# Layer norm's sums in four column strips, six slabs in spare places, modulation parts and work order moved

**Profile.** How to read it: one execution, slowest core, us unless ns; L and a number is a source line. 1 busy time by engine, 2 the same in 40 slices (tenths; PEclk the granted TensorE clock), 3 DMA queues, 4 the chain that set the end, 5 groups by cost and what they waited for, 6 DMA issues and landing times.

```text
span 1338.7 us, 27292 instructions; the slowest of 8 cores (1327.3 to 1338.7 us)
## 1 busy us (share of the span) xinstructions
PE 1252.6 (94%) x8619; PEld 637.0 (48%) x8756; DVE 947.4 (71%) x1406; ACT 842.7 (63%) x1461; POOL 369.1 (28%) x769
## 2 busy tenths in 40 slices
PE   2889999989999989999999989999999999999997
PEld 1355555555455445455554434455544444444445
DVE  2166977565676799879677867577667569968677
ACT  4578777776303968467685775788760397756464
POOL 4043221113221146445241312211121123425230
PEclk9989999999999999999999999999999999999999
DMA  9859556539999344565433764454478543645453
GB/s 180 167 74 142 95 74 108 82 63 147 169 181 195 64 79 64 80 130 76 64 57 50 169 136 86 70 79 76 65 126 181 96 79 64 95 79 78 74 87 126
DMA packets 112361, 137.49 MB, mean 103 GB/s; under 512 B 27600, under 2 KB 58336, under 8 KB 112224
## 3 DMA queue, kind: packets, MB, share of 16 engines
q0 software_dynamic: 66752, 98.51, 48.5%
q1 hardware_dynamic: 45472, 37.24, 10.3%
HBM read 211.29 MB, written 12.32 MB: 167 GB/s over the span
## 4 chain that ended last, share of the span: by engine, by line
PE 75%; ACT 7%; DMA 7%; issue 6%; DVE 4%; SPq 1%; POOL 0%; DVEq 0%; ACTq 0%; POOLq 0%
PE psb L475 35%; PE psb L798 21%; PE psb L541 7%; PE psb L778 3%; PE psb L740 2%; DMA X<-xT 2%; DMA WX<-w_ada 1%; PE psb L509 1%; DVE TB L1452 1%; DMA V<-UP 1%; PE psb L578 1%; PE psb L629 1%; ACT TB L1109 1%; ACT H L877 1%; DMA yT<-X 1%
## 5 line engine op out<-in xcount | busy, mean ns | idle before, releaser
L798 PE MATMUL psb<-H,WB 128*128 128x512 bf16 (+1 forms) x1883 | 360.7, 348 | 9.8 <-ACT TB L1109 4.7
L475 PE MATMUL psb<-H,WB 128*128 128x512 bf16 (+1 forms) x1778 | 342.3, 349 | 14.8 <-ACT RX L928 6.4
L798 PEld LDWEIGHTS psb<-H,WB 128*128 128x128 bf16 x1920 | 173.1, 98 | 193.0 <-issue 14.4
L475 PEld LDWEIGHTS psb<-H,WB 128*128 128x128 bf16 x1824 | 164.2, 98 | 188.1 <-issue 19.1
L1101 ACT ACTIVATE UPB<-psb 128x512 bf16<-128x512 f32 (+1 forms) x240 | 130.3, 543 | 114.6 <-PE psb L798 111.1
L1452 DVE SCALAR_TENSOR_TENSOR TB<-UPB,PV,TB 128x1024 f32<-128x1024 bf16 (+2 forms) x160 | 142.8, 893 | 60.0 <-ACT TB L1109 56.9
L1109 ACT ACTIVATE TB<-psb,PV 128x512 f32<-128x512 f32 (+1 forms) x240 | 174.4, 729 | 0.7 <-DVE GV L1467 0.6
L1454 DVE SCALAR_TENSOR_TENSOR TB<-UPB,PV,TB 128x1024 f32<-128x1024 bf16 (+2 forms) x160 | 144.0, 900 | 16.7
L852 ACT ACTIVATE SQ<-X 128x512 bf16<-128x512 f32 (+2 forms) x112 | 54.8, 524 | 110.8 <-DVE X L1239 74.6
L475 PE MATMUL psb<-GV,WB 128*128 128x512 bf16 (+1 forms) x626 | 121.3, 346 | 1.1 <-issue 0.3
L1239 DVE SCALAR_TENSOR_TENSOR X<-psb,MOD,X 128x512 f32<-128x512 f32 (+1 forms) x136 | 93.6, 715 | 38.8 <-PE psb L541 33.0
(11 more groups left out here) (170 smaller groups left out, 1769.7 us busy)
## 6 DMA issues: line engine op xcount, KB each, us to landing
WB<-w_in POOLq DMA_DIRECT2D x104, 256.0 KB, 5.3
WB<-w_up POOLq DMA_DIRECT2D x96, 256.0 KB, 4.1
X<-xT SPq DMA_DIRECT2D x48, 256.0 KB, 4.9
WB<-w_dn POOLq DMA_DIRECT2D x48, 256.0 KB, 3.7
WB<-w_ada POOLq DMA_DIRECT2D x32, 256.0 KB, 6.2
yT<-X SPq DMA_DIRECT2D x24, 256.0 KB, 3.3
WB<-w_ro POOLq DMA_DIRECT2D x32, 160.0 KB, 4.4
WX<-w_ada POOLq DMA_DIRECT2D x16, 256.0 KB, 24.2
```

The source lines that it names most:

```text
L475: ins = e.matmul(PSB[b][:, 0:ct.cn], lhsT=wt[:, k, :], rhs=rhs(k, ct), start=(k == 0), stop=(k == kc - 1))
L798: ins = e.matmul(PSB[b][:, 0:ct.cn], lhsT=wt[:, k, :], rhs=hr(k, ct), start=(k == 0), stop=(k == 7))
```

**Old kernel.**

| | before |
|---|---|
| median of 3 runs | 1337.63 us |
| the profiled execution, span | 1340.25 us, 1338.7 us (slowest core; others from 1327.3) |
| busy: PE, DVE, ACT, POOL | 94%, 71%, 63%, 28% |
| chain that ended last: PE, ACT, DMA, issue, DVE | 75%, 7%, 7%, 6%, 4% |
| PE idle, ended by ACT's squares (L852) | 28.0 us, of it 22.6 us in the first 130 us |
| PE idle, ended by a landing slab of w_in | 0.7 us |
| PE idle, ended by V's transfer, before w_conf_out | 3.2 us |
| granted clock of the core | 0.989 |

**Reference program.**

```python
# mod = silu(c) @ w_ada + b_ada -> shift1, scale1, gate1, shift2, scale2, gate2 (8 chunks of 128 each)
h = _rmsnorm(x, g_norm1) * (1 + scale1) + shift1
z = h @ w_in            # D_MODEL 1024 -> 6656
conf_v, conf_g, rnn_x, rnn_gate, mg_a, mg_b = jnp.split(z, IN_SPLITS, axis=-1)
u = conf_v * jax.nn.sigmoid(conf_g)
u, new_conf_buf = _causal_dwconv(conf_buf, u, w_conf_dw, b_conf_dw)      # width 31
u = jax.nn.silu(_layernorm(u, g_conf_ln, b_conf_ln))                     # over 1024 channels
y_a = u @ w_conf_out
xr, new_rconv_buf = _causal_dwconv(rconv_buf, rnn_x, w_rnn_conv, b_rnn_conv)   # width 4
...   # r, ig: block-diagonal gates of xr; a, bx from them
hs, h_last = _linear_scan(a, bx, h0)
y_b = (hs * jax.nn.gelu(rnn_gate)) @ w_rnn_out
x = x + gate1 * ((sigmoid(mg_a) * y_a + sigmoid(mg_b) * y_b) @ w_out)
h = _rmsnorm(x, g_norm2) * (1 + scale2) + shift2
up, new_ffn_buf = _causal_dwconv(ffn_buf, h @ w_up, w_ffn_dw, b_ffn_dw)  # width 3
g, v = jnp.split(up, 2, axis=-1)
x = x + gate2 * ((gelu(g) * v) @ w_down)                                 # D_FF 3072
y = _rmsnorm(x, g_final)
```

**Modification.** The two sums come from one bank: for each pair of groups, four matmuls of 128 x 32 weights (a strip of OB) write four strips of 32 partitions, two with values and two with squares. At the end ScalarE copies the bank to SBUF, two fp32 matmuls in each pass with the constant SEL add the strips and spread them over the partitions, and VectorE makes the mean as well as the variance. Slabs 8 to 13 are loaded into six of WX's places, once w_ada 0 to 5 are used up; what needs UP's memory waits for slab 13. The second loads of WX wait until the fifth chunk of the second tile of x has landed. The parts of w_ada 32 to 39 move from the o steps to the a steps, and 40 to 47 from the a steps to the first eight products with w_down. Both passes get another order of work.

```diff
+NSPARE = 6
...
-ORDERS = [("r0 k0 m0 k1 r1 r2 r3 k2 k3 G0 u0 k4 p0 G1 v0 u1 X0 r4 u2 k5 X1 v1 k6 S0 r5 v2 r6 k7 d0 d1 u3 m1 G2 G3 X2 X3 p1 "
-           "p2 r7 v3 u4 S1 k8 r8 X4 r9 p3 G4 u5 v4 G5 X5 m2 k9 t0 S2 d2 m3 u6 p4 X6 d3 v5 X7 t1 G6 d4 m4 d5 G7 t2 d6 d7 v6 "
-           "u7 t3 S3 m5 d8 d9 m6 G8 v7 p5 t4 G9 p6 d10 p7 d11 S4 d12 t5 m7 d13 d14 d15 t6 a0 t7 X8 a1 X9 L0 a2 a3 l0 l1 a4 "
-           "o0 l2 l3 a5 o1 a6 l4 l5 a7 l6 l7 o2 o3 o4 C0 C1 C2 C3 C4 o5 C5 o6 o7 C6 C7"),
-          ("r0 k0 m0 k1 k2 r1 k3 k4 u0 r2 r3 G0 u1 X0 r4 k5 G1 v0 v1 u2 S0 X1 r5 p0 v2 r6 G2 k6 u3 r7 X2 k7 d0 G3 X3 p1 u4 "
-           "d1 v3 p2 S1 k8 r8 r9 p3 X4 u5 m1 G4 v4 X5 k9 G5 S2 p4 m2 u6 d2 d3 m3 t0 v5 d4 X6 t1 G6 m4 X7 d5 G7 t2 d6 d7 v6 "
-           "t3 S3 d8 d9 m5 u7 G8 v7 G9 d10 p5 t4 d11 m6 S4 d12 d13 t5 p6 m7 d14 d15 p7 t6 a0 X8 a1 t7 X9 L0 o0 a2 l0 a3 a4 "
-           "l1 l2 l3 a5 a6 l4 a7 l5 o1 o2 l6 l7 o3 o4 o5 C0 C1 C2 C3 C4 o6 C5 C6 o7 C7")]
+ORDERS = [("r0 r1 k0 r2 m0 k1 r3 k2 G0 v0 p0 G1 u0 k3 k4 u1 X0 u2 r4 X1 k5 v1 S0 k6 r5 v2 r6 G2 d0 k7 m1 u3 r7 X2 d1 G3 v3 "
+           "p1 X3 S1 r8 u4 p2 k8 r9 X4 u5 G4 v4 G5 X5 m2 p3 S2 t0 k9 p4 d2 u6 m3 p5 d3 X6 v5 t1 G6 d4 m4 X7 d5 G7 t2 d6 d7 "
+           "v6 S3 u7 m5 t3 d8 p6 d9 G8 v7 G9 d10 d11 t4 p7 X8 m6 S4 d12 t5 d13 X9 d14 d15 t6 m7 t7 a0 a1 a2 L0 a3 l0 l1 o0 "
+           "a4 l2 a5 l3 l4 o1 a6 l5 a7 l6 l7 o2 o3 o4 C0 C1 C2 o5 C3 C4 C5 o6 o7 C6 C7"),
+          ("r0 r1 k0 k1 m0 k2 r2 k3 k4 u0 X0 r3 r4 G0 u1 G1 X1 v0 S0 v1 r5 v2 p0 u2 p1 r6 G2 k5 u3 X2 X3 G3 k6 v3 S1 p2 r7 "
+           "u4 d0 k7 k8 G4 d1 r8 p3 X4 u5 m1 v4 G5 r9 t0 m2 X5 k9 S2 p4 m3 u6 d2 d3 X6 v5 G6 d4 t1 m4 X7 d5 G7 d6 t2 d7 v6 "
+           "S3 d8 t3 m5 d9 G8 v7 u7 p5 G9 d10 t4 m6 p6 d11 S4 d12 d13 t5 d14 d15 p7 m7 t6 X8 a0 a1 X9 t7 o0 L0 l0 a2 a3 l1 "
+           "a4 l2 o1 a5 l3 a6 l4 l5 o2 a7 l6 l7 o3 o4 o5 C0 C1 C2 C3 C4 o6 C5 C6 o7 C7")]
...
                                         ins.then_inc(*mm.up("conv", p, i + h))
                     elif what == "st":
                         if i == 0:
-                            bs = bank(mean_a, p)
-                            bq = bank(var_v, "var", p)
-                            held.update((bs, bq))
-                            counts.bank[("sum", p)] = bs
-                            counts.bank[("sumsq", p)] = bq
+                            bs = bank(lsum_a, p)
+                            held.add(bs)
+                            counts.bank[("lsum", p)] = bs
                             w.wait_ge(*idn_in.at())
-                        for g in (2 * i, 2 * i + 1):
-                            w.wait_ge(*conv_a.at(p, g))
-                            ins = e.matmul(PSB[bs][:, 0:ncol], lhsT=OB, rhs=UP[:, g, 0:ncol], start=(g == 0), stop=(g == 31))
-                            if g == 31:
-                                ins.then_inc(*mm.up("sum", p))
-                            w.wait_ge(*sq_a.at("c", p, i))
-                            ins = e.matmul(PSB[bq][:, 0:ncol], lhsT=OB, rhs=SQC[:, i % 2, g % 2, 0:ncol], start=(g == 0), stop=(g == 31))
+                        w.wait_ge(*conv_a.at(p, 2 * i + 1))
+                        w.wait_ge(*sq_a.at("c", p, i))
+                        for q, src in enumerate((UP[:, 2 * i, 0:ncol], UP[:, 2 * i + 1, 0:ncol], SQC[:, i % 2, 0, 0:ncol], SQC[:, i % 2, 1, 0:ncol])):
+                            ins = e.matmul(PSB[bs][32 * q:32 * q + 32, 0:ncol], lhsT=OB[:, 32 * q:32 * q + 32], rhs=src, start=(i == 0), stop=(i == 15))
                         ins.then_inc(*sqmm.up("c", p, i))
                         if i == 15:
-                            held.difference_update((bs, bq))
+                            held.remove(bs)
+                    elif what == "lnstat":
+                        w.wait_ge(*sel_in.at())
+                        w.wait_ge(*lsum_a.at(p))
+                        for which, name in enumerate(("sum", "sumsq")):
+                            b = bank(mean_v if which == 0 else var_v, *((p,) if which == 0 else ("var", p)))
+                            counts.bank[(name, p)] = b
+                            e.matmul(PSB[b][:, 0:ncol], lhsT=SEL[64 * which:64 * which + 64, :], rhs=STAT[counts.bank.get(("lstat", p), 0)][64 * which:64 * which + 64, 0:ncol], start=True, stop=True).then_inc(*mm.up(name, p))
                     elif what == "mgb":
                         proj("mgb", (p, i), ("w_in", 44 + i), 8, hr, h1_ready, tiles, mgb_a)
                         if p == 0:
...
                                     ins = e.matmul(PSB[bo[ct.idx]][:, 0:ct.cn], lhsT=wt[:, k, :], rhs=ct.flat2(HG, j), start=(j == 0), stop=(j == 9))
                                 ins.then_inc(*mm.up("ro" if half else "ro0", p, i, ct.idx))
                             mm.also("slab", m)
-                        if p == 0:
-                            adaln(32 + i)
                     elif what == "mga":
                         proj("mga", (p, i), ("w_in", 36 + i), 8, hr, h1_ready, tiles, mga_a)
                         if p == 0:
-                            adaln(40 + i)
+                            adaln(32 + i)
                     elif what == "co":
                         proj("co", (p, i), ("w_co", i), 8, vr, v_ready, tiles, ya_v)
 
...
                             for half in (0, 1):
                                 up_tile(n, half, n, *got[half], ct)
                     elif what == "down":
+                        if p == 0 and n == 0:
+                            adaln(40 + i)
                         proj("dn", (p, n, i), ("w_dn", n, i), GF, gv_rhs(n), gv_ready(n), tiles, x_v)
                     elif what == "sums":
...
                             mgb_out(i, ct)
                         if p == 0:
                             adaln(24 + i)
-                    elif what == "lnstat":
+                    elif what == "st" and i == 15:
                         n = state["stat"]
-                        state["stat"] += 2
+                        state["stat"] += 3
                         ring_free(w, "stat", n, 3)
                         ring_free(w, "stat", n + 1, 3)
+                        ring_free(w, "stat", n + 2, 3)
+                        counts.bank[("lstat", p)] = n % 3
                         w.wait_ge(*conv4_v.at(p, 9, 1))
-                        mean, rstd = STAT[n % 3][:, 0:ncol], STAT[(n + 1) % 3][:, 0:ncol]
-                        w.wait_ge(*mm.at("sum", p))
-                        e.activation(out=mean, in_=PSB[counts.bank.get(("sum", p), 0)][:, 0:ncol], func=AF.Identity, scale=1.0 / D).then_inc(*mean_a.up(p))
+                        w.wait_ge(*sqmm.at("c", p, 15))
+                        e.activation(out=STAT[n % 3][:, 0:ncol], in_=PSB[counts.bank.get(("lsum", p), 0)][:, 0:ncol], func=AF.Copy).then_inc(*lsum_a.up(p))
+                        rstd = STAT[(n + 2) % 3][:, 0:ncol]
+                    elif what == "lnstat":
                         w.wait_ge(*var_v.at("var", p))
                         e.activation(out=rstd, in_=rstd, func=AF.Ln, bias=EPSB, scale=1.0).then_inc(*rstd_a.up("lnc", p))
                         w.wait_ge(*rstd_a.at("lnc", p))
...
                         for g in (2 * i, 2 * i + 1):
                             w.wait_ge(*ln_v.at("x", p, i))
                             e.activation(out=UP[:, g, 0:ncol], in_=LT[i % 3][:, g % 2, 0:ncol], func=AF.Silu, bias=pv("bln", g), scale=pv("gln", g)).then_inc(*silu_a.up(p, g))
-                    elif what == "ro":
-                        if p == 0:
-                            adaln(32 + i)
                     elif what == "mga":
                         w.wait_ge(*hg_v.at(p, GORD[9]))
                         for ct in tiles:
...
                                 pj = ps2(ct, "mga", p, i, ct.idx).rearrange("p (n s) -> p s n", s=4)
                             e.activation(out=bv, in_=pj, func=AF.Tanh, scale=0.5).then_inc(*mga_a.up("mga", p, i, ct.idx))
...
                     elif what == "evict" and i[1] < len(tiles):
                         up_out(n, i[0], tiles[i[1]])
                         last_tap(n, i[0], tiles[i[1]])
+                    elif what == "down" and p == 0 and n == 0:
+                        adaln(40 + i)
                     elif what == "act":
                         gelu(p, tiles, n, (i, i + 1) if n < NK0 else (0, 3))
                         if p < NPASS - 1 and n in (NSQ + 1, NSQ + 3):
...
                             w.wait_ge(*gelu_a.at("hg", p, j, ct.idx))
                         e.tensor_tensor(out=HG[:, j, 0:ncp], in0=TR[:, 0:ncp], in1=HG[:, j, 0:ncp], op=ALU.mult).then_inc(*hg_v.up(p, j))
                     elif what == "lnstat":
-                        (n1, meanb), (n2, rstdb) = stat(), stat()
+                        (n0, _), (n1, meanb), (n2, rstdb) = stat(), stat(), stat()
                         mean, rstd = meanb[:, 0:ncol], rstdb[:, 0:ncol]
-                        w.wait_ge(*mean_a.at(p))
+                        w.wait_ge(*lsum_a.at(p))
```

(95 more changed lines are left out.)

**Effect.** Change in run time: -1.0%.

The changed kernel took 1323.68 us in the median (1323.17 to 1325.95), the kernel before 1338.01 in the same sessions: a ratio of 0.9897, 95% interval 0.9878 to 0.9917, or -13.8 us. The profiled execution took 1323.97 us, its slowest core spanned 1322.4 us; TensorE was busy for 1242.1 us against 1252.6 before.

The account below looks back on a forecast made before the run. The prediction took TensorE, busy 94% of the span, to bound the kernel. From 1337.6 us it took 7.6 for the sums, 5 for the start and 3 for the order with the moved modulation parts: 1322 us, range 1311 to 1333.

Parts of the forecast that it names:

- TensorE sets the time: Whole kernel: TensorE is busy 94% of the span, so work it is spared or waits it makes count almost in full.
- The sums, forecast -7.6 us: Layer norm's channel sums: about 16 us become 6.4 us in groups of four strips, plus 2 us of SEL matmuls; net -7.6 us.
- The longer way of the statistics is covered: Layer norm statistics: the added copy, matmul and two VectorE steps are covered by the mga and ro work between.
- The order, forecast -3 us: Both passes: new order and moved modulation parts act on gaps such as TensorE's 10 us idle between 200 and 300 us; -3 us.
- The start, forecast -5 us: Between 20 and 60 us: x first moves early blocks' matmuls under w_ada's loading; 5 of TensorE's 12 lacking us won.
- The spare places, forecast nothing: Six spare slabs fill the empty transfer stretch at 60 to 80 us; only 0.7 us of TensorE's waits are on slabs, so nothing.
- The moved modulation parts: Modulation work moved to other steps: with the new order it acts on TensorE's idle gaps, -3 us for both together.
- The strongest way to the other side: Feed-forward's eight modulation parts and new order make VectorE or ScalarE late for a bank or convolution: 1340 us; no own chance given.

**Why the total came out and its terms did not.**

**What gained.** The change is 13.8 us faster (ratio 0.9897, 0.9878 to 0.9917), mainly because the layer norm's sums take TensorE 4.2 us instead of 14.8, and because the new order leaves other work between the last sums and the small matmul that adds them up. The sums need the order: alone, in the old order, they took 1.0022 of the time before (1.0002 to 1.0043), and the changed kernel with the old order 0.9964; with the old sums it took 0.9968. What the sums lacked in the second pass is shown to be this one wait: with the statistics' step moved one block of products later in the old order the wait of 3.6 to 3.9 us was gone on all eight cores, the second pass's mix stage took 328.6 us instead of 335.1, and the ratio was 0.9969 instead of 1.0022. The rest of the gain, some 5 us, comes with x's priority and the spare places.

**How far the total was luck.** The forecast was 15.6 us less, the measured gain 13.8, and the terms behind it erred both ways: the start gave less than its 5 us, the spare places more than nothing, the sums spared TensorE more than 7.6 us and alone returned none of it, and the order was worth three times its 3 us, though only together with the sums. The prices of sums and order can't be added up, so that the sum landed within 2 us is in part luck.

**TensorE sets the time.** Right, with a condition: work taken from it pays when it doesn't wait next for an engine that it now runs ahead of. The new sums alone spared 9.1 us of TensorE's work and the kernel took 3 us more, not less.

**The sums, forecast -7.6 us.** The mechanism, four strips side by side, was right, and the term mis-sized in three places. The old sums were put at 16 us and took 14.8. Four strips of 256 columns were put at 0.20 us, from strips of 512 columns whose group came to 0.31 us; they start 0.12 us apart, or 0.17 with the step to the next work counted in. The fp32 matmuls were put at 2 us and took 1.5. TensorE's saving is 9.1 us.

**The longer way of the statistics is covered.** Right for the order that ships and the point on which the whole rests: with the statistics' step close behind the last sums, as in the old order, TensorE stood 3.9 us for ScalarE's copy, which itself waited for VectorE's last product of the scan, and TensorE then ran at the 1.2 GHz level, so that 20 matmuls took 6.98 us instead of 4.49.

**The order, forecast -3 us.** Undersized, and the step that failed most: it was priced as idle time picked up in gaps such as the 10 us between 200 and 300 us, apart from the sums. In that window TensorE's busy time rose by only 1.3 us (90.05 to 91.30). Putting the old order back cost 9 us, of which 7.0 in the second pass; most of these are a wait of 4.0 to 4.3 us for ScalarE's copy on every core and the slow clock after it. That wait did not exist before the change; the new sums create it and the new order avoids it.

**The start, forecast -5 us.** It gave 3.2 us in the median of the cores. x first does bring the second tile sooner (on one core a block of 48 matmuls began at 48.0 us instead of 51.5), but the matmuls of four blocks that were to run under w_ada's loading stand behind the sample tile's sums in TensorE's order and still came last; what moved is all of it together. The slowest core of the profiled execution gained nothing, its last piece of x landed at 63.8 us against 62.7. Letting w_ada in only after that last piece gained nothing either (1326.09 us, start 74.8).

**The spare places, forecast nothing.** Too low. The 0.7 us of waiting for a slab was read on the slowest core alone; over the eight cores of the kernel before it is 0.5 to 4.7 us, 2.0 in the median, and in the changed kernel none. Without the spare places and without x's priority the wait was back on six cores (2.0 to 3.5 us) and the first mix stage was 2.6 us longer, besides 3.0 us at the start. The two were not taken out one by one, so that the spare places alone remove the wait is likely and not shown.

**The moved modulation parts.** No gain: 2.5 us less in the first pass's mix stage and w_conf_out, 2.7 us more in its feed-forward.

**The strongest way to the other side**, that the order and these parts make VectorE or ScalarE late, did not happen in the changed kernel: TensorE's longest wait for ScalarE in the second pass's mix stage is 2.6 us on core 4, against 3.2 before. Its kin did when the new sums stood in the old order.

**What stays open.** In the first pass the new sums alone gained only 2.6 us of the 4.7 that they spare there, with or without the later step, though TensorE waits for no copy there; putting the old sums back into the changed kernel cost 6.9 us in the same stage, some of it by the statistics' step that had to move with them. And the wait for the convolution's transfer ahead of w_conf_out (0.3 to 3.2 us over the cores; the stage took 48.9 us against 45.8) is gone in every kernel built from the changed one, whichever part was put back, so no part of the change can be named for it.

**What to carry to other kernels.**

A sum over partitions that needs few output rows can go as four column strips of 128 x 32 weights, four matmuls in little more than the time of one (0.12 us from set to set for 256 columns, 0.17 with the step to other work). The step that adds the strips up again is a new point where TensorE waits for ScalarE, so put a block of independent products between the last sum and it; here that was worth about 7 us, 6.5 of them in the second pass's mix stage, half as much as the whole change brought. When work is taken from the busiest engine in a fixed order, look at which instruction it reaches too early, and read such a difference on all cores and not on the slowest: there the start seemed to lose 1.3 us while the median gained 3.2, and a wait of 2.0 us in the median looked like 0.7.

**What the runs showed of the hardware that was not expected.**

A wait of 3.9 us cost about 6.5 us, since the granted clock stood at 0.50 (the 1.2 GHz level) for the 3.8 us after it, while TensorE was busy throughout. Four 128 x 32 matmuls of 256 columns started within 0.01 us of each other and the next four 0.12 us later, although each also loads its own weights (0.09 us); the matmul of another kind behind them started only 0.21 us after.
